# First attention loads moved into the projection stage, attention load order changed, and a feed-forward that applies one norm factor late

## What was changed

- SBUF buffers get fixed places. Those that the first attention loads fill (`ka`, `kb`, `va`, `kr`, `bs`, `vs`) lie where `project` has weights or activations that its last ten units no longer read; for that the low parts of the weights lie four slots further round.
- In `project`, SyncE issues the keys of heads 0 and 1 and the gates of groups 0 and 1 in seven portions behind the first own-token units, and the values after the last one. `attend` no longer issues these.
- In `attend`, the constants `pick` and `mask` and the queries `q` are issued by ScalarE's queue; the decode queries, forget values and cache loads are issued in steps 1 to 6 and not ahead of the steps, and decode scoring begins at step 10 and not 2 (what follows it moves by the same eight steps). The gating of `gr` on VectorE moves from ahead of the steps to step 0 and no longer holds up the first softmax tile.
- In the last stage, the feed-forward takes `x*g2` without the factor 1/rms. That factor is multiplied into the gate product ahead of the sigmoid and into the down product. All low parts of weights are made by VectorE, none by GpSimd. Seven of the eight squares are summed on VectorE, so the column sums take two matmuls and not eight. The last output stores are split over two queues.

```diff
 def project(nc, d):
+            def turned_slot(part, n):
+                return (n + 4 * part) % NSLOTW
...
+            def prefetch(i):
+                if i == 0:
+                    sp.wait_ge(unit_done, FIRST_OWN)
+                    n = sum(x[2] != OWNB for x in STAGED)
+                    for r in range(NSTAGE):
+                        sp.wait_ge(stored[r], 16 * len(range(r, n, NSTAGE)))
...
+                h, piece = (0, i) if i < 3 else (1, i - 4)
+                if i == 3:
+                    (kr and bs of groups 0 and 1)
+                elif i < 7:
+                    (one of three portions of ka and kb of head h)
+                elif i == 7:
+                    (vs of groups 0 and 1)
+                else:
+                    (va of heads 0 and 1)
...
+                if 0 <= u - FIRST_OWN - 1 < 7:
+                    prefetch(u - FIRST_OWN - 1)
             store(NU - 2)
             store(NU - 1)
+            prefetch(7)
+            prefetch(8)
...
 def attend(nc, d):
-SCORES_AT = {2 + 2 * c: c for c in range(NCC + 1)}
-SEXP_AT = 3 + 2 * NCC
+SCORES0 = 10
+SCORES_AT = {SCORES0 + 2 * c: c for c in range(NCC + 1)}
+CACHE_AT = {2 + 2 * i: i for i in range(CRING)}
+SEXP_AT = SCORES0 + 1 + 2 * NCC
...
-            load_gates(0)
-            load_gates(1)
             load_head(0)
-            sp.dma_start(pick[:], d["pick"]).then_inc(c_in, 16)
-            sp.dma_start(q[:], d["gqT"].rearrange("(g p) t -> p g t", p=P)).then_inc(c_in, 16)
-            sp.dma_start(mask[:], d["gla_mask"]).then_inc(c_in, 16)
             load_head(1)
-            load_head_values(0)
...
-            for i in range(2):
-                load_cache(i)
-            load_values(0)
             sp.dma_start(st[:, 0], d["state"]).then_inc(st_in, 16)
-            load_values(1)
...
+                if step in CACHE_AT:
+                    if step == 2:
+                        sp.wait_ge(gate, 1 + GH)
+                    load_cache(CACHE_AT[step])
...
+            act.dma_start(pick[:], d["pick"]).then_inc(c_in, 16)
+            act.dma_start(mask[:], d["gla_mask"]).then_inc(c_in, 16)
+            act.dma_start(q[:], d["gqT"].rearrange("(g p) t -> p g t", p=P)).then_inc(c_in, 16)
...
-                if n == 0:
-                    dve.wait_ge(gate, 1 + GH)
...
 def merge_and_ffn(nc, d):
-            for t in range(0, NTILE, 2):
-                subtract_high(pool, t).then_inc(w_lo_even, 1)
...
             for t in range(KD):
                 high_w(t + SPLIT)
+                act.wait_ge(added, t + 1)
+                act.activation(h2[:, HI, t], x2[:, t], ACT.Copy, scale=g2[:, t:t + 1]).then_inc(h_hi, 1)
                 square(t)
             root(0)
-            for k in range(KD):
-                act.wait_ge(scaled, k + 1)
-                act.activation(h2[:, HI, k], sq[:, k], ACT.Copy).then_inc(h_hi, 1)
...
             for n in range(NF):
-                dve.wait_ge(sig, n + 1)
-                dve.tensor_tensor(sg[:, n % 2], bank(gate_tile(n)), sg[:, n % 2], ALU.mult).then_inc(silu, 1)
+                dve.wait_ge(tile_done, gate_tile(n) + 1)
+                if n == 0:
+                    invert(0)
+                dve.tensor_tensor(zz[:, n % 2], bank(gate_tile(n)), inv[:, 0], ALU.mult).then_inc(z_made, 1)
                 if n:
                     low_a(n - 1)
+                dve.wait_ge(sig, n + 1)
+                dve.wait_ge(z_made, n + 1)
+                dve.tensor_tensor(zz[:, n % 2], zz[:, n % 2], sg[:, n % 2], ALU.mult).then_inc(silu, 1)
+                low_w(gate_tile(n) + SPLIT)
...
+                dve.tensor_tensor(yd[:], bank(down_tile(n, 1)), inv[:, 0], ALU.mult).then_inc(y_down, 1)
+                dve.tensor_tensor(y[:, n], yd[:], x2[:, n], ALU.add).then_inc(y_added, 1)
...
-            for t in range(KD):
+            for t in range(N_GATE + 1):
                 product(t)
-                if t:
-                    total(0, t - 1)
-            total(0, KD - 1)
-            for t in range(N_GATE, NTILE):
+            total(0, False)
+            total(0, True)
+            for t in range(N_GATE + 1, NTILE - 1):
                 product(t)
-                if t >= down_tile(1, 1) and TILES[t][2] == 1:
-                    total(1, TILES[t][1] - 1)
-            total(1, KD - 1)
+            total(1, False)
+            product(NTILE - 1)
+            total(1, True)
```

More of the change, by code:

```diff
@@ L59, with scope @@
 C_GR = C_GG + RANK
-def scope(nc, ctx):
+SB_BASE, SB_TOP = 1152, 229344
+W_BYTES, H_BYTES = 4 * 14 * D, 4 * 2 * 8 * 512
+AT_W = SB_BASE
+AT_H = AT_W + 2 * W_BYTES
+AT_KA = AT_W + 4 * 10 * D
+AT_KB = AT_KA + 4 * 2 * SEQ
+AT_VA = AT_H
+AT_KR = AT_H + H_BYTES
+AT_BS = AT_KR + 4096
+AT_VS = AT_BS + 4096
+def scope(nc, ctx, held=()):
     sems = []
+    free = [[SB_BASE, SB_TOP]]
+    for start, size in held:
+        i = next(i for i, (lo, hi) in enumerate(free) if lo <= start and start + size <= hi)
+        free[i:i + 1] = [[free[i][0], start], [start + size, free[i][1]]]
     def retire():
@@ L69, in scope, with sb @@
     ctx.callback(retire)
-    def sb(name, shape, dt=F32):
-        return ctx.enter_context(nc.sbuf_tensor(name, shape, dt))
+    def sb(name, shape, dt=F32, at=None):
+        if at is None:
+            size = -(-int(np.prod(shape[1:])) * (2 if dt == BF16 else 4) // 32) * 32
+            room = next(z for z in free if z[1] - z[0] >= size)
+            at = room[0]
+            room[0] += size
+        return nc.alloc_sbuf_tensor_at(name, shape, dt, offset=at)
     def sem(name):
@@ L124 @@
 NU = len(UNITS)
+FIRST_OWN = NU - len(SECOND_WAVE)
 STAGED = [x for x in UNITS if x[0] != "f"]
@@ L180, in project @@
     with ExitStack() as ctx:
[L181 to L185, removed]
+        sb, sem, psum = scope(nc, ctx, [(AT_W, 2 * W_BYTES), (AT_H, 2 * H_BYTES)])
+        w_high = sb("w_high", [P, NSLOTW, KD * P], F32R, AT_W)
+        w_raw = sb("w_raw", [P, NSLOTW, KD * P], F32, AT_W + W_BYTES)
+        w = (w_high, sb("w_low", [P, NSLOTW, KD * P], F32R, AT_W + W_BYTES))
         wf_high = sb("wf_high", [P, KD, FW], F32R)
-        with nc.sbuf_tensor("wf_raw", [P, KD, FW], F32) as wf_raw:
-            pass
+        wf_raw = sb("wf_raw", [P, KD, FW])
         wf = (wf_high, sb("wf_low", [P, KD, FW], F32R))
[L190 to L195, removed]
+        x_square = sb("x_square", [P, 2, KD * BLK], F32, AT_H)
+        h_high = sb("h_high", [P, 2, KD * BLK], F32R, AT_H)
+        x_raw = sb("x_raw", [P, 2, KD * BLK], F32, AT_H + H_BYTES)
+        h_ring = (h_high, sb("h_low", [P, 2, KD * BLK], F32R, AT_H + H_BYTES))
         stage = sb("stage", [P, NSTAGE, BLK])
@@ L296, in _ @@
         def _(sp):
+            def prefetch(i):
[4 more added lines that the diff above has]
+                        sp.wait_ge(stored[r], 16 * len(range(r, n, NSTAGE)))
+                    for r in range(2):
+                        sp.wait_ge(parts_stored[r], 32 * (len(KEYS) // 2))
+                    sp.wait_ge(kb_stored, 32 * NMAIN)
+                    sp.wait_ge(g_stored, 32 * OWNB)
+                h, piece = (0, i) if i < 3 else (1, i - 4)
+                if i == 3:
+                    for g in range(2):
+                        tok, n = (0, 256) if g else (SEQ, NEW)
+                        for buf, name in ((d["kr"], "gkT"), (d["bs"], "gsum")):
+                            sp.dma_start(buf[:, g, :, 0:n], d[name][:, tok:tok + n].rearrange("(g p) t -> p g t", p=P)).then_inc(d["g_in"][g], 16)
+                elif i < 7:
+                    rows = slice(h * HD, (h + 1) * HD)
+                    if piece == 0:
+                        sp.dma_start(d["ka"][0:HD, h].bitcast(F32), d["k_hi"][rows]).then_inc(d["k_in"][h], 16)
+                        sp.dma_start(d["kb"][HD:HD + 2, h].bitcast(F32), d["kb_split"][h]).then_inc(d["k_in"][h], 16)
+                    elif piece == 1:
+                        sp.dma_start(d["kb"][0:HD, h].bitcast(F32), d["k_hi"][rows]).then_inc(d["k_in"][h], 16)
+                    else:
+                        sp.dma_start(d["ka"][HD:P, h].bitcast(F32), d["k_lo"][rows]).then_inc(d["k_in"][h], 16)
+                elif i == 7:
+                    sp.dma_start(d["vs"][0:NEW, 0, 0], d["gv"][SEQ:NTOK, :]).then_inc(d["gv_in"][0], 16)
+                    sp.dma_start(d["vs"][:, 1], d["gv"][0:256, :].rearrange("(c p) v -> p c v", p=P)).then_inc(d["gv_in"][1], 16)
+                else:
+                    sp.dma_start(d["va"][:, 0], d["new_v"][0:SEQ, 0:P].rearrange("(j p) c -> p j c", p=P)).then_inc(d["v_in"][0], 16)
             def load_w(s):
@@ L753 @@
 B_PT, B_FO, B_L, B_TO, B_KV, B_SA = 2, 3, 4, 5, 6, 7
+SHARED = {
+    "ka": ([P, 2, SEQ], F32R, AT_KA), "kb": ([HD + 2, 2, SEQ], F32R, AT_KB), "va": ([P, 2, KT, FOX // VPART], F32, AT_VA),
+    "kr": ([P, 2, 2, GRP], F32, AT_KR), "bs": ([P, 2, 2, GRP], F32, AT_BS), "vs": ([P, 2, GCH, GVW], F32, AT_VS),
+}
+SHARED_AT = [(AT_KA, 8 * SEQ), (AT_KB, 8 * SEQ), (AT_VA, 16384), (AT_KR, 16384)]
 TICK0 = 6
@@ L783, in attend @@
```

(90 more changed lines are left out.)

95 lines of the change are left out of this document (43 added, 52 removed).

## What the kernel has to compute

```python
def _rmsnorm(x, g):
    y = xf * lax.rsqrt(jnp.mean(jnp.square(xf), axis=-1, keepdims=True) + EPS)
    return y * g

h = _rmsnorm(y_p, norm1_g)
fq, fk, fv, logf, gq, gk, gv, glog, gr = _project(h, w_in, w_gate2, b_gate2, b_forget)
fox_o = _fox_prompt(fq, fk, fv, logf)          # 8 heads of 64, causal softmax with forget bias
gla_o, S = _gla_prompt(gq, gk, gv, glog)       # 4 heads, gated linear attention, a scan over chunks
y_p = y_p + _merge(fox_o, gla_o, gr, gla_norm_g, w_out)
y_p = y_p + (silu(h2 @ w_gate) * (h2 @ w_up)) @ w_down    # h2 = _rmsnorm(y_p, norm2_g), D_FF = 2816
y_prompt = _rmsnorm(y_p, final_norm_g)
# the sample request: the same, with attention over the cached rows and the running GLA state
```

## Baseline

| | us |
|---|---|
| median of 3 runs | 1060.13 (1056.35 to 1062.33) |
| the profiled execution's own time | 1055.69 |
| its span (slowest core, core 4) | 1054.1 |
| spans of all cores | 1038.6 to 1054.1 |

### Profiler output for the unedited kernel

How to read it: one execution, slowest core, us unless ns; L and a number is a source line. 1 busy time by engine, 2 the same in 40 slices (tenths; PEclk the granted TensorE clock), 3 DMA queues, 4 the chain that set the end, 5 groups by cost and what they waited for, 6 DMA issues and landing times. The chain is left out here.

```text
span 1054.1 us, 16311 instructions; the slowest of 8 cores (1038.6 to 1054.1 us)
## 1 busy us (share of the span) xinstructions
PE 852.3 (81%) x5563; PEld 689.0 (65%) x5563; DVE 485.7 (46%) x815; ACT 367.1 (35%) x643; POOL 245.2 (23%) x118
## 2 busy tenths in 40 slices
PE   0699999899999999980248868877764799999995
PEld 0597687678767867870014445554544699999994
DVE  2841363561454137101748745456323367777322
ACT  2432221430341134111115455454533354445331
POOL 2460011110030012012413322222003234444430
PEclk9999999999999999995559888898886999999998
DMA  8203134311422362419897654790018435556611
GB/s 277 93 6 121 47 120 150 92 60 51 160 71 72 123 167 85 147 43 199 164 282 199 202 118 109 214 226 21 29 32 282 158 104 181 186 180 228 192 53 41
DMA packets 62031, 139.29 MB, mean 132 GB/s; under 512 B 11872, under 2 KB 30576, under 8 KB 57040
## 3 DMA queue, kind: packets, MB, share of 16 engines
q1 hardware_dynamic: 59488, 127.59, 41.4%
q10 hardware_dynamic: 2464, 10.66, 3.1%
HBM read 108.88 MB, written 29.35 MB: 131 GB/s over the span
## 5 line engine op out<-in xcount | busy, mean ns | idle before, releaser
L1938 PE MATMUL ps_ffn<-h,wsp_n 128*128 128x260 f32 x1056 | 130.3, 287 | 4.3 <-DVE h L1885 4.2
L1938 PEld LDWEIGHTS ps_ffn<-h,wsp_n 128*128 128x128 f32 x1056 | 129.8, 191 | 5.4 <-issue 5.2
L1764 POOL TENSOR_TENSOR wsp_n<-wraw_n,wsp_n 128x1024 fp32r<-128x1024 f32 (+1 forms) x34 | 90.8, 2672 | 141.9 <-ACT wsp_n L1806 141.9
L697 PE MATMUL ps_project<-h_high,w_high 128*128 128x512 f32 (+2 forms) x320 | 118.6, 371 | 2.0 <-POOL h_low L385 2.0
L697 PE MATMUL ps_project<-h_high,w_low 128*128 128x512 f32 (+2 forms) x320 | 117.1, 366 | 0.0
L697 PE MATMUL ps_project<-h_low,w_high 128*128 128x512 f32 (+2 forms) x320 | 116.7, 365 | 0.0
L385 POOL TENSOR_TENSOR h_low<-x_raw,h_high 128x2048 fp32r<-128x2048 f32 (+2 forms) x10 | 42.5, 4249 | 296.1 <-ACT h_high L425 296.1
L697 PE MATMUL ps_project<-w_high,h_high 128*128 128x512 f32 (+1 forms) x272 | 107.2, 394 | 0.0
L697 PE MATMUL ps_project<-w_low,h_high 128*128 128x512 f32 (+1 forms) x272 | 106.2, 390 | 0.0
L697 PE MATMUL ps_project<-w_high,h_low 128*128 128x512 f32 (+1 forms) x272 | 106.1, 390 | 0.0
L1066 POOL TENSOR_TENSOR kx<-kx,kr 128x1024 f32<-128x1024 f32 (+1 forms) x27 | 59.7, 2214 | 188.4 <-ACT kx L1119 188.4
(11 more groups left out here) (203 smaller groups left out, 1356.5 us busy)
## 6 DMA issues: line engine op xcount, KB each, us to landing
w_raw<-in_w_in SPq DMA_DIRECT2D x24, 512.0 KB, 13.0
wraw_n<-in_w_gate SPq DMA_DIRECT2D x22, 512.0 KB, 3.3
wraw_n<-in_w_up SPq DMA_DIRECT2D x22, 512.0 KB, 4.4
wraw_n<-in_w_down SPq DMA_DIRECT2D x16, 704.0 KB, 5.1
x_raw<-in_x_all ACTq DMA_DIRECT2D x8, 1024.0 KB, 8.9
cache<-in_cache_k SPq DMA_DIRECT2D x8, 1024.0 KB, 12.9
cache<-in_cache_v SPq DMA_DIRECT2D x8, 1024.0 KB, 8.0
out_new_kT<-stage SPq DMA_DIRECT2D x16, 256.0 KB, 3.0
```

What stands on the lines that cost most here:

```text
L697: last = pe.matmul(out, lhs, rhs, start=k == 0 and m == 0, stop=k == KD - 1 and m == 2)
L1764: return e.tensor_tensor(wsp[:, t % SPLIT, LO, 0:k], wraw[:, t % RAW, 0:k], wsp[:, t % SPLIT, HI, 0:k].bitcast(F32), ALU.subtract)
L1938: last = pe.matmul(bank(t), wsp[:, t % SPLIT, w, k], rhs, start=i == 0 and k == 0 and m == 0, stop=(kind != "down" or i == 1) and k == dep ...
```

## Expected

Loads were taken to bound the start of attention, TensorE the feed-forward. 33 us from attention plus 11 us from the last stage made 44 us less, giving 1016 us, with a range of 1000 to 1036 us.

## On the chip

New time over old: 0.9665, so faster.

The changed kernel takes 1025.14 us (median of 4 runs, 1023.87 to 1026.16); the kernel before, timed beside it, 1060.84 us (1056.35 to 1062.33). The ratio is 0.9665, with a 95% interval of 0.9639 to 0.969: 35.7 us less.

What follows compares the result with a forecast made beforehand.

Steps and rivals of the forecast that it cites:

- 44 us forecast: Whole kernel: 33 us off the attention stage plus 11 us off the last stage, giving 1016 us.
- the two waits of TensorE there: Start of attention: 36.3 us for the queries' low part and 24.6 us at later scores, 61 us, mostly gone.
- 33 us forecast: Attention stage: saving expected from moving about 5 MB of loads under the projection, masks first and cache later.
- some 25 us of VectorE's own preparation: Start of attention: the part, some 25 us, expected to stay when TensorE's first two waits mostly go.
- the cache loads, moved later, fit under the steps: Attention: cache loads issued after the first softmax steps should fit under the steps; no size of its own.
- 11 us forecast: Last stage: about 5 us without the root, about 5 us from column sums, 1 us from root table and stores.
- The 5 us forecast for the column sums: Last stage: six column-sum matmuls fewer in each half save about 5 us.
- taking the inputs without the root saves about 5 us: Between output projection and gate product, TensorE busy 5.67 of 10 us: inputs without the root save about 5 us.
- the low clock at this hole: Between output projection and gate product: TensorE's clock of 0.57, noted without a saving of its own.
- 1 us forecast: End of the kernel: the earlier root table and the split stores save 1 us.
- VectorE can carry all the low parts: Feed-forward: some 34 more operations of about 1.2 us beside 98.77 us busy still fit in 160 us.
- The strongest counter-case: Feed-forward: VectorE's chain outlasts TensorE's pair by 2.5 us on 22 pairs, cache late; about 1068 us, chance of slower 0.03.

## Review

### Why the prediction came out as it did

The forecast was 1016 us with a range of 1000 to 1036 us; the kernel takes 1025.14 us. The direction and the place were right, and the sum was too large: 44 us forecast, 35.7 us measured.

**The main cause.** The kernel was held at the start of the attention stage by its one in-order load queue. The forecast had the place, loads that bound the start of attention, and the two waits of TensorE there; it had neither the stops of the queue nor the gates behind them. SyncE needed 22.28 us to issue eight loads of 1 KB behind the keys and values, 17.81 us of it for the first, and stood twice more for 7 to 8 us at a large load; the gates that VectorE needs in its first step left at 530.55 us, and VectorE stood 12.42 us for them. After the change they left at 495.17 us. The distance between the first and the seventh score matmul fell from 39.8 to 20.2 us on the mean core, and the attention stage got 21.6 us shorter there. With only the early loads, and the old order of all other loads, the kernel took 1027.78 us where the kernel before took 1058.65 us; the early loads are enough for most of the gain. With only the new order it took 1032.7 us. The last stage is worth 8.1 us by itself, so the early loads alone are worth 22.8 us in attention, the order alone 17.9 us, and both together 27.6 us, not the sum of 40.7 us. They are two cures for one wait. Which parts of the new order count was tried for one only: the gates of group 2 ahead of the cache, in the kernel before, gave 7.0 us.

**Attention: 33 us forecast, 27.6 us by the times, 21.6 us on the mean core of the traces.** The step that was mis-sized is the one that let the first two waits of TensorE, 61 us together, mostly go but for some 25 us of VectorE's own preparation (61 less 25 is 36 us, of which the forecast took 33). The waits fell to 39.2 us (28.0 and 11.2). The wait for the first score was taken as a wait for the moved loads, but it hung on more than those: with the new order alone the first score stood 33.2 us behind the projection, as before. VectorE's first gate operation came 14.4 us earlier (483.76 instead of 498.20 us, each on the slowest core), while the first score came 5.6 us earlier on the mean core. What came between, in the trace after the change:

```profile
ACT L1218 <- DMA gn<-in_gla_norm_g: 18.5, 1, 18.5
```

ScalarE has the sigmoid of the output gate first in its program order. It stood idle for 18.5 us until a load of 2 KB landed, 12.1 us after its issue; the exponentials that VectorE waits for stood behind it. No run took the sigmoid from that place, so what it costs is not measured. Putting the 1.5 MB of values behind the queries brought the first score 2.9 to 4.6 us forward, and the ratio to the kernel before stayed the same (0.966 against 0.9665). The forecast did not say that the order and the early loads cure the same wait; it named one sum for both, which is why this did not harm it. That the cache loads, moved later, fit under the steps was right: before, TensorE waited 4.4 us for cache rows at the start of attention, after the change it waits for none.

**The last stage: 11 us forecast, 8.1 us measured alone.** The 5 us forecast for the column sums came where those had stood: on the mean core the output projection takes 25.8 us and not 29.6, the down products 63.9 us and not 66.0. The step that failed is "taking the inputs without the root saves about 5 us" at the edge between the two halves. The root did leave the path, but TensorE waited 7.8 us there before and 7.8 us after. From the end of the output projection to the 121st of the 1056 matmuls behind it the mean core took 25.8 us before and 26.7 us after, and 23.9 us with the new last stage alone, so the edge gave between nothing and 2 us. The additions to the residual had moved into a ring of ScalarE and VectorE, 3.53 us a tile, which was slower than TensorE's 3.16 us a tile, so that those of the last tiles came late. With only the addition put ahead of the low part of the next weights, TensorE's wait fell to 0.9 us, the stretch just named to 16.7 us, and the ratio to the kernel before from 0.9665 to 0.9599, which is 7.0 us. The forecast named the low clock at this hole and gave it no term, and the change left it as it was: a window of 10 us around the hole stood at a mean of 0.57 before and after, between the two levels of 1.2 and 2.4 GHz, and at 1.00 behind the output projection once the hole was gone.

**The tail: 1 us forecast, half of it came, on six cores of eight.** From the last down product to the end all cores take 13.2 to 13.6 us before; after, six take 12.8 to 13.1 us and two take 15.5 and 15.8 us, so the mean did not fall (13.4 and 13.6 us). In the trace before, a load of ScalarE's table took 1.28 us there, and it is gone; a second VectorE operation of 0.43 us has come in. Why two cores took longer stays open.

**VectorE can carry all the low parts: forecast and right.** TensorE is busy 160.00 of 160 us in the feed-forward before and after. VectorE's busy time rose from 98.77 to 105.37 us only, though it does twice as many low parts. The forecast had reckoned with some 40 us more (34 operations of 1.2 us over the whole last stage); why it is less is told below. The strongest counter-case, a VectorE chain longer than TensorE's pair of products, did not come. Its time of 1068 us does not follow from its own terms either: 22 pairs of 2.5 us are 55 us, which with nothing gained in attention and the 11 us of the last stage kept ends at about 1104 us.

**What none of these steps had.** The slowest core sets the time, and the cores drew together, from 15.5 us between fastest and slowest to 7.1 us. That is 3.7 us of the 29.5 us between the two profiled runs. Before, the seventh score stood at 538 to 539 us on four cores and at 545 to 546 us on the other four; after, all eight have it between 516.0 and 518.6 us. It takes both parts of the change: with the early loads alone fastest and slowest core lie 12.5 to 24.6 us apart, with the new order alone 9.5 to 15.8 us, with both 6.1 to 8.8 us. By what way the order does this is not shown.

### What to carry to other kernels

Look at how long the issuing queue takes over small loads: 22 us for eight loads of 1 KB, nearly all of it for the first, says that what stands behind them comes late, whatever its size. Either queue less ahead of them (start big loads in the stage before) or put what is needed first in front. Do one and measure before doing both: here the second bought the mean core nothing and drew the cores together. So look at the spans of all cores, and not only at the slowest. When a scalar factor is taken off the path of a product, look next at who now releases that product: here a weight preparation ahead of an addition, in the order of two engines, kept the hole ahead of that product open, and one swap of lines gave 7 us.

### What the runs showed of the hardware

The same VectorE operation on 128x260 values took 5.4 times as long, in the mean, in the kernel in which GpSimd worked beside it. The rows of the low part of `a` in the feed-forward, first before and then after (busy us, mean ns, idle before):

```profile
L1867 DVE TENSOR_TENSOR a<-act_in,a 128x260 fp32r<-128x260 f32 x22 | 50.7, 2306 | 17.7 <-ACT a L1840 17.1 <-ACT a L1843 0.6
```

```profile
L1930 DVE TENSOR_TENSOR a<-act_in,a 128x260 fp32r<-128x260 f32 x21 | 9.0, 429 | 19.7 <-ACT a L1886 19.7
```

The timelines before, of VectorE and of GpSimd, lay one beside the other:

```profile
898.24 2.41 DVE L1867 TENSOR_TENSOR a<-act_in,a 128x260 fp32r<-128x260 f32 x1 [0.83 <-ACT a L1840]
```

```profile
897.98 2.39 POOL L1764 TENSOR_TENSOR wsp_n<-wraw_n,wsp_n 128x1024 fp32r<-128x1024 f32 x1 [3.41 <-ACT wsp_n L1806]
```

GpSimd began its subtraction 0.26 us ahead of VectorE's and ended at 900.37 us; VectorE's ended at 900.65 us. Two of the 22 in the kernel before took 0.43 us, as all do after. So some 41 us of VectorE's busy time in that stretch (50.7 less 22 times 0.43) went with the even tiles that GpSimd made, and taking those over cost VectorE almost nothing. The Trainium skill, on the page "SBUF — State Buffer" in the section "Who interferes with whom", says that a VectorE instruction with two inputs in SBUF contends with a GpSimd instruction that reads SBUF, that the port pair they share is an exclusive lock, and that the order of issue decides who blocks. By that rule, the trace agrees: 2.41 us beside GpSimd, 0.43 us without it. No run here took GpSimd's part away alone.

With the early loads the DMA engines moved 176 GB/s under TensorE's matmuls at 440 to 470 us, where they had moved 50 GB/s, and TensorE was not slowed (busy 29.42 of 30 us). The masks and queries that the change issues from ScalarE and not from SyncE still took 8.0 and 9.0 us to land while the values of SyncE's queue were on the way (15.6 and 13.5 us before the change, from SyncE). The Trainium skill, on the page "DMA: Bandwidth & Descriptors" in the section "Issuing engines are not separate DMA queues", says that loads of both issuing engines run on the same 16 DMA engines and interleave. This trace fits it, but no run here moved the issuing engine alone.

Two profiled kernels with the same attention stage differ by 3.0 us in it (309.1 and 306.1 us on the mean core), so smaller differences between the traces above are not read as effects.
